# A mixture-of-experts decoder layer: ten weight buffers for eleven, and TensorE's expert stage as a loop

## What was changed

The buffers become ten, all inside the arena that the mixers' ring and work areas share; the late load of the eleventh is gone, and unit i goes into buffer i modulo 10. With ten buffers and six units an expert, the assignment of units to buffers repeats every five experts. On TensorE, expert 0 and expert 31 stay outside, and experts 1 to 30 are a hardware loop of six turns with five experts in its body. Inside it `it`, `g` and the expert's number are register expressions, so that the waits on counts and the column of `weight` are too. The other engines stay unrolled. Since `it` is no integer in the loop, each of the 30 experts runs the matmul on `ident` into the GATE bank in `add_choice_bias` that so far only the further passes ran, now with 32 columns instead of 128.

```diff
--- before.py
+++ after.py
@@ -110,11 +110,11 @@
 GU_UNITS = 4
 DOWN_UNITS = 2
 EXPERT_UNITS = GU_UNITS + DOWN_UNITS
-BUFFERS = 11
+BUFFERS = 10
 LAST_IN_PARTS = (GU_UNITS - 1, EXPERT_UNITS - 1)
-BUFFER_ORDER = (8, 2, 3, 7, 0, 9, 1, 4, 5, 6, 10)
-LATE = 4
+BUFFER_ORDER = (8, 2, 3, 7, 0, 9, 1, 4, 5, 6)
+PERIOD = math.lcm(EXPERT_UNITS, BUFFERS) // EXPERT_UNITS
 LAST_FIRST = (EXPERTS - 1) * EXPERT_UNITS
 GAIN_PLACE = (LAST_FIRST + EXPERT_UNITS) % BUFFERS
 PAD = -3.4e38
@@ -178,7 +178,7 @@
             return at(name, offset, shape, dt)
         arena = where[0]
-        buffers = [sb(f"buffer{i}", [P, BIG]) for i in range(BUFFERS - 1)]
+        buffers = [sb(f"buffer{i}", [P, BIG]) for i in range(BUFFERS)]
         def in_buffer(i, byte=0):
             return arena + i * 4 * BIG + byte
@@ -197,7 +197,6 @@
         assert AREA_D + 4 * UNIT + 4 * KC * (SEQ + 2) <= 2 * 4 * BIG
         g_fin = at("g_fin", in_buffer(BUFFER_ORDER[GAIN_PLACE]), [P, D])
-        buffers.append(at(f"buffer{BUFFERS - 1}", where[0], [P, BIG]))
         h_tok = sb("h_tok", [P, TT, D])
         area_b = sb("area_b", [P, KC * SEQ])
@@ -383,24 +382,30 @@
             eng.wait_ge(slot_in[n % RING], 16 * (n // RING + 1))
-        def place(it, u):
+        def place(it, u, turn=None):
             if isinstance(it, int) and it < EXPERTS:
                 i = it * EXPERT_UNITS + u
                 return i % BUFFERS, i // BUFFERS + 1
+            if turn is not None:
+                i = (1 + turn[1]) * EXPERT_UNITS + u
+                return i % BUFFERS, turn[0] * (PERIOD * EXPERT_UNITS // BUFFERS) + (i // BUFFERS + 1)
             i = LAST_FIRST + u
             return i % BUFFERS, it + (i // BUFFERS + 1 - (EXPERTS - 1))
-        def buffer_of(it, u):
-            return buffers[BUFFER_ORDER[place(it, u)[0]]]
+        def buffer_of(it, u, turn=None):
+            return buffers[BUFFER_ORDER[place(it, u, turn)[0]]]
         def in_parts(it, u):
             return isinstance(it, int) and it == EXPERTS - 1 and u in LAST_IN_PARTS
-        def wait_expert_unit(eng, it, u):
-            at, loads = place(it, u)
+        def wait_expert_unit(eng, it, u, turn=None):
+            at, loads = place(it, u, turn)
             eng.wait_ge(buffer_in[at], loads * 16)
         def taken(tile):
@@ -416,12 +421,19 @@
             else:
                 eng.wait_ge(unit_used, n + 1)
-        def expert_passes(eng, start, body, finish, end=None):
+        def expert_passes(eng, start, body, finish, end=None, period=None):
             start(0)
-            for e in range(EXPERTS):
-                body(0, e)
+            if period:
+                body(0, 0)
+                with eng.Fori(0, (EXPERTS - 2) // period) as j:
+                    for c in range(period):
+                        body(0, j * period + (1 + c), (j, c))
+                body(0, EXPERTS - 1)
+            else:
+                for e in range(EXPERTS):
+                    body(0, e)
             finish(0)
             eng.wait_ge(route_step, ROUTE_STEPS)
             count = eng.value_load(most_i[0:1, 0:1], min_val=0, max_val=2 * SEQ)
@@ -544,11 +556,6 @@
                         i = it * EXPERT_UNITS + u
                         if i < BUFFERS:
                             continue
-                        if i == BUFFERS + LATE:
-                            sp.wait_ge(h_moved, 1)
-                            sp.wait_ge(hg_ready, 2 * TT)
-                            sp.wait_ge(squared, 1 + 2 * TT)
-                            load_expert_unit(*divmod(BUFFERS - 1, EXPERT_UNITS)[:1], *divmod(BUFFERS - 1, EXPERT_UNITS))
                         sp.wait_ge(unit_used, N_MIX + i - BUFFERS + 1)
                     else:
                         sp.wait_ge(unit_used, it * EXPERT_UNITS + (N_MIX + u + 1 - EXPERT_UNITS))
@@ -844,7 +851,7 @@
                 if not (isinstance(it, int) and it == 0):
                     pe.wait_ge(scat_ready, it)
                 if not isinstance(it, int):
-                    pe.matmul(ps[:, GATE, 0:P], tb("ident"), tb("ident"), start=True, stop=True,
+                    pe.matmul(ps[:, GATE, 0:EXPERTS], tb("ident"), tb("ident", 0, EXPERTS), start=True, stop=True,
                               skip_group_check=True)
                 for b in range(2):
                     for h in range(2):
@@ -875,7 +882,7 @@
                 gather(g, r * EXPERTS)
                 flip_gathered(g)
-            def body(r, e):
+            def body(r, e, turn=None):
                 it = r * EXPERTS + e
                 g = r * (EXPERTS + 1) + e + 1
                 first_expert = isinstance(it, int) and it == 0
@@ -888,7 +895,7 @@
                         lo = r2 * 2 * D_FF + b * D_FF + h * HALF
                         mm = pe.matmul(ps[h * SLOTS:(h + 1) * SLOTS, GATE + b, :],
                                        xg_t[:, 2 * (u % 2) + r2, (u // 2) * SLOTS:(u // 2 + 1) * SLOTS],
-                                       buffer_of(it, u)[:, lo:lo + HALF],
+                                       buffer_of(it, u, turn)[:, lo:lo + HALF],
                                        start=False, stop=(u == GU_UNITS - 1 and r2 == 1), skip_group_check=True)
                     return mm
@@ -898,7 +905,7 @@
                         pe.wait_ge(last_part_in[u], 16)
                         for b in range(2):
                             gate_up(u, 0, b)
-                    wait_expert_unit(pe, it, u)
+                    wait_expert_unit(pe, it, u, turn)
                     if u < GU_UNITS - 1:
                         for r2 in range(2):
                             for b in range(2):
@@ -948,7 +955,7 @@
                     h = r2 % 2
                     return pe.matmul(ps[h * SLOTS:(h + 1) * SLOTS, Y0 + n, :],
                                      act_t[:, r2, v * SLOTS:(v + 1) * SLOTS],
-                                     buffer_of(it, GU_UNITS + v)[:, lo:lo + HALF],
+                                     buffer_of(it, GU_UNITS + v, turn)[:, lo:lo + HALF],
                                      start=(v == 0 and r2 < 2), stop=(v == 1 and r2 >= 2), skip_group_check=True)
                 pe.wait_ge(act_t_ready, it + 1)
@@ -960,7 +967,7 @@
                         for n in range(2):
                             for r2 in range(2):
                                 down(v, r2, n)
-                    wait_expert_unit(pe, it, GU_UNITS + v)
+                    wait_expert_unit(pe, it, GU_UNITS + v, turn)
                     if v == 0:
                         for q in range(2):
                             for n in range(2):
@@ -989,7 +996,7 @@
                     for t in range(TT):
                         scatter(t, n).then_inc(scattered, 1)
-            expert_passes(pe, start, body, finish)
+            expert_passes(pe, start, body, finish, period=PERIOD)
         @block.scalar
```

## What the kernel has to compute

```python
h = h + merged @ w_out                       # token mixers (convolution and attention) end here
hn = rmsnorm(h, norm_ffn_g)
logits = hn @ router_w + router_b            # 32 experts
top_val, top_idx = lax.top_k(logits, 4)
top_w = softmax(top_val)
...
gu = xb @ w_gate_up[e] + b_gate_up[e]        # (tokens of e) x 1024 @ 1024 x 2048
gate = minimum(gu[:, :D_FF], 7.0)
up = clip(gu[:, D_FF:], -7.0, 7.0)
act = (up + 1.0) * (gate * sigmoid(1.702 * gate))
y = act @ w_down[e] + b_down[e]              # 1024 x 1024
h = h + (the y of each token's four experts, weighted with top_w)
out = rmsnorm(h, norm_final_g)
```

## Baseline

| | us |
|---|---|
| median of 3 runs | 1220.25 (1218.93 to 1222.46) |
| the profiled execution, its own time | 1218.52 |
| its span in the profile | 1216.3 |
| TensorE matmuls busy | 1187.0 (98%) |
| VectorE busy | 328.0 (27%) |
| ScalarE busy | 298.6 (25%) |
| GpSimd busy | 154.8 (13%) |
| moved by DMA | 454.09 MB, mean 373 GB/s |

### One profiled run, no edit

The page is one execution under the profiler, slowest core; times in us unless marked ns, Lnnn a source line. Parts: engine busy times, 40 slices in busy tenths (PEclk is TensorE's granted clock), DMA queues, the critical chain, the costliest instruction groups (busy, mean ns, idle before and its releaser), DMA issues.

```text
span 1216.3 us, 14379 instructions
## 1 busy us (share of the span) xinstructions
PE 1187.0 (98%) x6170; PEld 593.0 (49%) x6170; DVE 328.0 (27%) x646; ACT 298.6 (25%) x488; POOL 154.8 (13%) x60
## 2 busy tenths in 40 slices
PE   9999999999999999999999999999999999999997
PEld 8988898785333333433333333334333333333333
DVE  5647932353111112111221111122111211111112
ACT  6855544433111111111111111111111111111112
POOL 4553276762000000000000000000000000000000
PEclk9999999999999999999999999999999999999999
DMA  9964445779999999999999999999999999999994
GB/s 328 299 196 148 130 149 183 248 277 385 426 427 429 427 426 429 425 428 429 427 427 425 429 429 425 428 428 427 428 429 426 429 427 427 428 427 428 429 424 198
DMA packets 65681, 454.09 MB, mean 373 GB/s; under 512 B 6577, under 2 KB 27185, under 8 KB 40785
## 3 DMA queue, kind: packets, MB, share of 16 engines
q1 hardware_dynamic: 65472, 452.89, 91.1%
q10 hardware_dynamic: 144, 0.26, 0.1%
HBM read 452.09 MB, written 1.05 MB: 373 GB/s over the span
## 4 chain that ended last, share of the span: by engine, by line
PE 75%; DMA 16%; DVE 4%; ACT 2%; POOL 1%; issue 1%; another core or an unknown queue 0%; SPq 0%; DVEq 0%; ACTq 0%
PE ps L889 29%; DMA buffer<-in_w_gate_up 16%; PE ps L949 15%; PE ps L707 9%; PE ps L684 7%; PE ps L835 4%; PE ps L868 2%; PE ps L870 2%; PE ps L852 2%; PE ps L934 1%; PE ps L862 1%; ACT area_a L1167 1%; POOL w_lo L579 1%; DVE w_lo L1214 1%; DVE rows L1294 0%
## 5 line engine op out<-in xcount | busy, mean ns | idle before, releaser
L889 PE MATMUL ps<-buffer,area_a 128*64 128x512 f32 x2048 | 461.0, 596 | 9.9 <-DMA buffer<-in_w_gate_up 9.2
L889 PEld LDWEIGHTS ps<-buffer,area_a 128*64 128x64 f32 x2048 | 140.3, 137 | 297.9 <-issue 273.3
L949 PE MATMUL ps<-buffer,area_a 128*64 128x512 f32 x1024 | 227.0, 595 | 4.3 <-DMA buffer<-in_w_down 0.6
L579 POOL TENSOR_TENSOR w_lo<-ring,w_hi 128x1024 fp32r<-128x1024 f32 x44 | 139.7, 3176 | 128.6 <-ACT w_hi L1011 117.5
L1458 DVE TENSOR_SCALAR area_a<-ps 128x512 f32<-128x512 f32 x32 | 22.1, 692 | 443.0 <-PE ps L889 443.0
L949 PEld LDWEIGHTS ps<-buffer,area_a 128*64 128x64 f32 x1024 | 70.3, 137 | 135.5 <-issue 126.0
L1474 DVE SCALAR_TENSOR_TENSOR y_lo<-ps,small,y_hi 128x512 fp32r<-128x512 f32 x64 | 48.1, 751 | 275.5 <-ACT y_hi L1173 245.4
L1011 ACT CAST w_hi<-ring 128x2048 fp32r<-128x2048 f32 x43 | 82.2, 1911 | 97.6 <-PE ps L707 61.8
L684 PE MATMUL ps<-a_hi,w_hi 128*128 128x256 f32 x320 | 91.8, 287 | 0.8 <-POOL w_lo L579 0.8
L1158 ACT COPY area_a<-ps 128x512 f32<-128x512 f32 x32 | 18.8, 586 | 294.8 <-PE ps L835 294.8
L684 PE MATMUL ps<-a_lo,w_hi 128*128 128x256 f32 x320 | 90.5, 283 | 0.0
(11 more groups left out here) (160 smaller groups left out, 1005.9 us busy)
## 6 DMA issues: line engine op xcount, KB each, us to landing
buffer<-in_w_gate_up SPq DMA_DIRECT2D x127, 2048.0 KB, 31.9
buffer<-in_w_down SPq DMA_DIRECT2D x63, 2048.0 KB, 31.6
ring<-in_w_in SPq DMA_DIRECT2D x31, 1024.0 KB, 6.5
ring<-in_w_conv_out SPq DMA_DIRECT2D x4, 1024.0 KB, 5.0
ring<-in_w_attn_out SPq DMA_DIRECT2D x4, 1024.0 KB, 5.1
ring<-in_w_out SPq DMA_DIRECT2D x4, 1024.0 KB, 5.0
buffer<-in_w_gate_up SPq DMA_DIRECT2D x2, 1024.0 KB, 46.6
buffer<-in_w_down SPq DMA_DIRECT2D x2, 1024.0 KB, 44.1
```

The costliest lines, as they stand in the source:

```text
L579: pool.tensor_tensor(w_lo[n % AHEAD][:, UNIT // 2:], ring[:, n % RING, UNIT // 2:], w_hi[n % AHEAD][:, UNIT // 2:].bitcast(F32), ALU.subtr ...
L889: mm = pe.matmul(ps[h * SLOTS:(h + 1) * SLOTS, GATE + b, :], xg_t[:, 2 * (u % 2) + r2, (u // 2) * SLOTS:(u // 2 + 1) * SLOTS], buffer_of(i ...
L949: return pe.matmul(ps[h * SLOTS:(h + 1) * SLOTS, Y0 + n, :], act_t[:, r2, v * SLOTS:(v + 1) * SLOTS], buffer_of(it, GU_UNITS + v)[:, lo:lo ...
```

## Expected

Weight transfers were taken to set the end, with TensorE having only about 10 us to spare. Gap 4 us plus loop 14 us, less 4 us of hidden register work, gave +14 us: 1234 us, range 1222.5 to 1254 us.

## Measured

Run time stayed within half a per cent, up by 0.27%.

Median after the change: 1223.58 us (1221.74 to 1227.43, 16 runs), before, in the same comparison, 1220.34 us (1217.81 to 1222.52, 16 runs). The ratio is 1.0027, with a 95% interval of 1.0018 to 1.0037: about 3.3 us slower. The profiled execution took 1222.88 us, its span is 1220.6 us.

What follows compares the result with a forecast made beforehand.

Steps and rivals of the forecast that it cites:

- The first term: Start of the expert stage: without the eleventh buffer the DMA idles some 3 to 5 us, never won back: +4 us.
- the second term: TensorE's loop over 30 experts: small matmul 7 to 8 us, register waits 12, jumps 9; of 28 us about 14 come through.
- the strongest to the other side: Expert stage: register work and jumps hide wholly, small matmul fits TensorE's slack, missing buffer costs under 3 us: about 1222 us.

## Review

### Why the prediction had the direction and missed the size

**The main cause is the missing eleventh buffer.** The weights of the 32 experts are 403 MB in 192 units, and from 330 us until the last ones land, from 1194 us on before and from 1200 us on after, the DMA engines move them at about 428 GB/s without a break, so any time in which the DMA engines stand idle at the start of the stage is missing at the end. With eleven buffers the late one gets its load once the residual is moved, and this load covers the time until expert 0's down matmuls free the next buffer. With ten, the DMA idled 4.0 us from 322 to 330 us in the profile of ten buffers with TensorE unrolled and 5.3 us in that of the full change. Ten buffers with TensorE unrolled took 1.0036 (1.0022 to 1.0050) of the time before, the full change 1.0027 (1.0018 to 1.0037): on balance nothing is left that the loop has to explain. Leaving out 3.7 us of TensorE work ahead of those down matmuls closed the gap to 0.6 us and took 4.4 us off the changed kernel, which was then, loop and small matmul included, at 0.9991 (0.9979 to 1.0003) of the time before; the same cut in the kernel before, which has no gap, took off 1.6 us. Taking a tenth buffer away too made a second gap, and the DMA idled 5.0 us more.

**The first term held, its size in part by luck.** The prediction said that the DMA would stand idle for some 3 to 5 us behind 321.5 us and that this would never be won back, +4 us. The gap is there and the measured loss is 3.3 us. But the two numbers do not match one to one. In the profiled execution the gap was 5.3 us, 1.3 us longer than without the loop, since TensorE's clock was at 1.2 GHz (granted 0.50) from about 321 to 324 us and the down matmuls took 8.51 instead of 7.09 us; TensorE did the same work up to there as in the kernel before, where the clock stayed up at this place. And the stage from expert 0's first gate/up matmul to expert 31's first down matmul grew by only 2.2 us in that profile, while 1.7 of the 4.3 us between the two spans stand behind it, where every looped kernel is 1.4 to 1.9 us longer than the unrolled ones. This end the prediction did not have.

**The step that failed is the size of the second term, the loop.** The prediction put 28 us of TensorE time on it: 7 to 8 us for the extra small matmul, 12 us for waits whose values are worked out in registers, 9 us for jumps (six of 1.5 us, where the loop jumps back five times), and let 14 us of it through as the loss beyond the gap's 4 us, less 4 us of hiding. The trace has 0.34 us an expert, 28.24 against 27.90 us, and that is the small matmul alone; it makes 10.2 us for 30 experts, somewhat over the estimate of 0.25 us each. The first expert of each of the six turns takes 0.08 us more, 0.5 us in all. The register work adds nothing else that can be seen between matmuls, and at the jumps back there is no idle time. Both were taken without a row that priced them, 21 us together, and cost 0.5 us at most. The Trainium skill, Advanced Engine Details and Errata, Sequencer and Instruction Queues, says that the sequencer pushes an engine's instructions into a queue, that others can be read and queued while it executes a control instruction, and it gives TensorE a queue depth of 64. By that, register work done ahead is hidden as long as the queue holds matmuls, and the trace agrees: TensorE is busy all through the looped experts.

**Most of the 10.7 us that remained were hidden.** TensorE waited 9.8 us for weights before. Counted as the stage's length less TensorE's own work without a wait (902.8 less 890.5 us) its room was 12.3 us, and with ten buffers unrolled, where the weights come later, 13.7 us. The loop took 10.7 us and the fall of the clock 1.4, so that some 2 us were left, and the waits for weights in the profile of the full change are 2.0 us. When the same small matmul was run twice in each of the 30 experts, 6.6 us went in, the waits were gone and the time rose by 4.2 us: 2.4 us had been left, close to the 2.0 us of waits. The prediction did compare its loop costs with the room and with the gap; with 10.7 us for 28 in the same sum nothing would have come through, and it would have said about 1224 us. The case that the prediction called the strongest to the other side, register work and jumps hidden wholly and the small matmul in TensorE's slack, about 1222 us, was nearer than its forecast of 1234 us; only the gap was not under 3 us in it.

**A loop is not free of charge as such.** With eleven buffers the assignment repeats only after eleven experts. A loop with this body stood for 2.51 us at its one jump back, with the next instruction as the only thing to wait for, and fetched as much code as the unrolled kernel (53 instruction packets, 50 before), while the body of five experts fetched half (24) and jumped without a wait. Behind the stall the clock fell to 1.2 GHz for about 3 us, and the next expert took 1.7 us more. That kernel took 1.0027 of the time before with no gap in its transfers at 322 us. It had used up TensorE's room (0.6 us of waits left), but its stage was only 0.3 us longer in the profile, so where its 3.3 us come from is shown only in part: 1.4 us stand behind the last down matmuls' start, as in the other looped kernels, and 2.1 us ahead of expert 0, where the clock fell in its profile and not in that of the kernel before. A loop of the short body with all eleven buffers cannot be had, so the loop alone, as it is in the full change, was not timed. The Trainium skill, Runtime: NRT & Kernel Launch, Instruction fetch mechanics, states that code comes in blocks of 16 KiB, that TensorE holds 2048 instructions, and that a taken branch to code outside the current window of two blocks forces a fetch before execution goes on. The rows bear the fetch out for the long body, and for the short one they show a branch back without one: one expert is 136 matmuls and as many weight loads, 1,360 instructions in the short body and 2,992 in the long one, without the waits. Two blocks of 256 instructions are 512; the short body is longer than that and jumped back without a wait, so for TensorE the measurement decides.

**What stays open.** With fewer instruction packets the last weights landed more evenly: with 24, the DMA engines fell from full share to nothing in about 3 us, with 50 in about 7 us, and the last down matmuls came 2.1 us earlier in the looped kernel than in the unrolled one with ten buffers. The loop of eleven experts, with 53 packets, landed its weights as unevenly as the unrolled kernels, so it goes with the packets and not with the loop. By this the short loop gives some 2 us back, and the longer end takes some 1.6 us of it away. The medians (1.0027 with the loop and 1.0036 without) point the same way as the sum, but their intervals overlap, so it is a reading of single profiles and not a measured gain. That the instruction packets cause the unevenness was not tried by itself, and the cause of the longer end of the looped kernels was not looked for.

### What to carry to other kernels

Where transfers set the end, count the idle time of the DMA engines at the start of the stage and price a buffer by it: the eleventh here was worth 4.0 us of idle time of the 4.9 us that a unit takes, since the reader freed its first buffers late. Extra work on an engine that waits now and then is to be set against the sum of its waits, plus what the same change adds to them (9.8 + 4 us against 10.7 us here), before any of it is added to the time. A loop's cost is read from three places in a trace: the period of one body, the idle time at the jump back, and what stands behind the loop. Between a body of about 1,360 and one of about 2,992 instructions the second went from nothing to 2.51 us here. When two kernels are compared for one small addition, the same place of the loop body has to be taken in both: the first expert of a turn is 0.08 us longer than the others, as much as a third of the 0.22 us sought.

### What the runs showed of the hardware

- Waits on counts from registers, some twenty an expert, cost TensorE nothing visible: the period of a looped expert is that of an unrolled one plus the added matmul (28.24 and 27.90 us), with 0.08 us more in the first expert of each turn.
- Jumping back over about 1,360 matmul and weight-load instructions cost nothing; over about 2,992 it cost 2.51 us once, and the instruction queue moved 53 packets instead of the 50 of the unrolled kernel.
- A 128x32 float32 matmul of two instructions takes 0.34 us of TensorE's time at 2.4 GHz when it stands in a row of others, a second one behind it adds 0.22 us.
- A wait costs TensorE more than its idle time: 17 waits with 9.8 us of idle time made the stage 12.3 us longer than its work without a wait, some 0.15 us more for each.
- All four kernels with a loop on TensorE took 18.6 to 19.1 us from the start of the last down matmuls to the end of the span, all four without one 17.2 to 17.3 us.
- TensorE's clock fell to its lower level of 1.2 GHz for some 3 to 4 us in single executions, at different places: at about 321 us in the changed kernel, where TensorE had been busy throughout for over 20 us, and at 322 us in the one with the small matmul twice; at 645 us behind the 2.51 us at the long body's jump; at 982 us behind an idle time of about 2 us in the unrolled one with ten buffers; and between 290 and 298 us in the profiles of five of the six experiments, behind the routing, where TensorE stood idle at times. The kernel before was as idle there (1.15 busy us of the two from 290 to 292) and its clock stayed up. In this last place the fall put off expert 0 by 1.2 to 2.1 us.
